# A third kind of pass, for 129 to 176 rows, in a mixture-of-experts kernel

**Profile.** The page is one execution under the profiler, slowest core; times in us unless marked ns, Lnnn a source line. Parts: engine busy times, 40 slices in busy tenths (PEclk is TensorE's granted clock), DMA queues, the critical chain, the costliest instruction groups (busy, mean ns, idle before and its releaser), DMA issues. The chain is left out here.

```text
span 2758.5 us, 38851 instructions
## 1 busy us (share of the span) xinstructions
PE 2516.8 (91%) x12088; PEld 1975.1 (72%) x12089; DVE 1686.4 (61%) x2630; ACT 1352.1 (49%) x1830; POOL 268.0 (10%) x360
## 2 busy tenths in 40 slices
PE   6899999988873999999999999999999999994897
PEld 5566777766762777878877878798879988873343
DVE  6566543342335887766778777766766677663553
ACT  3344444452112666655656665656655656552121
POOL 1111011100112000000000000000000000001220
PEclk8999999988885999999999999999999999997899
DMA  3064414433445999876969696966876668674531
GB/s 119 9 211 138 138 54 138 145 105 120 142 76 172 320 360 352 303 255 220 329 251 360 231 342 219 343 220 227 299 261 218 227 224 305 217 270 159 195 136 58
DMA packets 329511, 584.05 MB, mean 212 GB/s; under 512 B 17464, under 2 KB 106040, under 8 KB 329376
## 3 DMA queue, kind: packets, MB, share of 16 engines
q1 hardware_dynamic: 302720, 497.88, 51.8%
q0 software_dynamic: 16192, 47.11, 5.4%
q10 hardware_dynamic: 10528, 38.15, 4.0%
HBM read 496.53 MB, written 86.56 MB: 211 GB/s over the span
## 5 line engine op out<-in xcount | busy, mean ns | idle before, releaser
L1574 DVE TENSOR_TENSOR e_lo<-e_raw,e_hi 128x2048 fp32r<-128x2048 f32 x346 | 790.5, 2286 | 183.6 <-ACT e_hi L1404 183.2
L1404 ACT ACTIVATE e_hi<-e_raw 128x2048 fp32r<-128x2048 f32 x346 | 659.9, 1912 | 186.8 <-PE e_prod L1342 90.7
L1302 PE MATMUL e_prod<-e_xT,e_hi 128*128 128x448 f32 x1456 | 485.4, 384 | 1.8 <-ACT e_y L1431 1.7
L1304 PE MATMUL e_prod<-e_xT,e_lo 128*128 128x224 f32 x1664 | 410.5, 267 | 0.0
L1280 PE MATMUL e_prod<-e_hi,e_xT 128*128 128x512 f32 x1216 | 399.3, 400 | 1.1 <-issue 1.1
L1304 PEld LDWEIGHTS e_prod<-e_xT,e_lo 128*128 128x128 f32 x1664 | 326.5, 196 | 6.1 <-issue 2.1
L1302 PEld LDWEIGHTS e_prod<-e_xT,e_hi 128*128 128x128 f32 x1456 | 283.4, 195 | 21.0 <-ACT e_y L1431 5.0
L1280 PEld LDWEIGHTS e_prod<-e_hi,e_xT 128*128 128x128 f32 x1216 | 232.3, 191 | 57.0 <-issue 3.7
L1280 PE MATMUL e_prod<-e_lo,e_xT 128*128 128x512 f32 x608 | 243.1, 400 | 0.0
L1342 PE MATMUL e_prod<-e_hi,e_act_hi 128*128 128x512 f32 x568 | 229.6, 404 | 0.0
L1342 PE MATMUL e_prod<-e_hi,e_act_lo 128*128 128x512 f32 x568 | 224.1, 394 | 0.0
(11 more groups left out here) (303 smaller groups left out, 3734.8 us busy)
## 6 DMA issues: line engine op xcount, KB each, us to landing
e_raw<-in_w_e_dram SPq DMA_DIRECT2D x384, 1024.0 KB, 9.5
scratch_y<-m_zeros SPq DMA_DIRECT2D x23, 2048.0 KB, 10.4
scratch_y<-e_y ACTq DMA_DIRECT2D x32, 512.0 KB, 8.1
m_w_raw<-in_w_in_dram SPq DMA_DIRECT2D x24, 512.0 KB, 4.4
scratch_y<-e_y ACTq DMA_DIRECT2D x13, 384.0 KB, 9.6
m_prob<-in_x_dram SPq DMA_DIRECT2D x8, 512.0 KB, 3.9
m_w_raw<-in_w_out_dram SPq DMA_DIRECT2D x8, 512.0 KB, 4.2
m_kT<-in_x_dram SPq DMA_DIRECT2D x8, 512.0 KB, 4.1
```

Source lines behind the costliest of these rows:

```text
L1302: nc.tensor.matmul(out[:, :, 0:BR], w_hi[:, k, cols], xT[:, kk, :, :], start=kk == 0, stop=False)
L1304: ins = nc.tensor.matmul(out[:, 1, 0:BR], w_lo[:, k, cols], xT[:, kk, 0, :], start=False, stop=False)
L1404: nc.scalar.activation(hi[c % (AHEAD + 1)][:, :, :], raw[c % RAW][:, :, :], ACT.Copy).then_inc(s("hi"), 1)
L1574: nc.vector.tensor_tensor(lo[slot][:, :, :], raw[c % RAW][:, :, :], hi[slot][:, :, :].bitcast(F32), ALU.subtract).then_inc(s("lo"), 1)
```

**Starting point.**

| | before |
|---|---|
| time, median of 3 runs | 2760.22 us (2757.28 to 2761.31) |
| the profiled execution | 2760.14 us |
| its span | 2758.5 us |
| mean granted TensorE clock | 0.946 |
| PE busy | 2516.8 us (91%) |
| PE weight loads busy | 1975.1 us (72%) |
| VectorE (DVE) busy | 1686.4 us (61%) |
| ScalarE (ACT) busy | 1352.1 us (49%) |
| HBM traffic over the span | 211 GB/s |

**Computes.**

```python
h = xb @ w1[e] + b1[e]                       # (rows, 1024) @ (1024, 2048), f32
glu = jnp.minimum(h[..., ::2], 7.0)
lin = jnp.clip(h[..., 1::2], -7.0, 7.0)
act = glu * jax.nn.sigmoid(1.702 * glu) * (lin + 1.0)
y = act @ w2[e] + b2[e]                      # (rows, 1024) @ (1024, 1024), f32
```

**Change tried.** A constant `NARROW = P + P * 3 // 8`, 176, is added. The body for over 128 rows takes the number of columns `m` as an argument on TensorE, ScalarE and VectorE, and is built twice on each of them: with 224 for passes of over 176 rows and with 176 for those of 129 to 176. The first product, the sums, the features and the splits of the activations work on `m` columns. The second product, the weights' loads and splits, the gather and the transposes of the rows are as before. A second branch, inside the one on 128 rows, chooses between the two.

```diff
+        NARROW = P + P * 3 // 8
...
-            def up_two(p, c):
+            def up_two(p, c, m):
...
-                                nc.tensor.matmul(out[:, :, 0:BR], w_hi[:, k, cols], xT[:, kk, :, :],
+                                nc.tensor.matmul(out[:, :, 0:m], w_hi[:, k, cols], xT[:, kk, :, 0:m],
                                                  start=kk == 0, stop=False)
-                            ins = nc.tensor.matmul(out[:, 1, 0:BR], w_lo[:, k, cols], xT[:, kk, 0, :],
+                            ins = nc.tensor.matmul(out[:, 1, 0:m], w_lo[:, k, cols], xT[:, kk, 0, 0:m],
                                                    start=False, stop=False)
...
                     with pe.If(rows > P):
-                        body_two()
+                        with pe.If(rows > NARROW):
+                            body_two(BR)
+                        with pe.Else():
+                            body_two(NARROW)
...
-                            nc.scalar.activation(part[f % 2][:, v, :], prod[f % 3][:, v, WF:WF + BR], ACT.Identity,
+                            nc.scalar.activation(part[f % 2][:, v, 0:m], prod[f % 3][:, v, WF:WF + m], ACT.Identity,
...
-                        nc.vector.tensor_tensor(h[f % 2][:, :, :], prod[f % 3][:, :, 0:BR], part[f % 2][:, :, :],
+                        nc.vector.tensor_tensor(h[f % 2][:, :, 0:m], prod[f % 3][:, :, 0:m], part[f % 2][:, :, 0:m],
                                                 ALU.add).then_inc(s("h"), 1)
...
                             if big:
-                                body_two()
+                                with dve.If(rows > NARROW):
+                                    body_two(BR)
+                                with dve.Else():
+                                    body_two(NARROW)
```

More of the change, by code:

```diff
@@ L1301, in up_two @@
                             if not last:
-                                nc.tensor.matmul(out[:, :, 0:BR], w_hi[:, k, cols], xT[:, kk, :, :],
+                                nc.tensor.matmul(out[:, :, 0:m], w_hi[:, k, cols], xT[:, kk, :, 0:m],
                                                  start=kk == 0, stop=False)
-                            ins = nc.tensor.matmul(out[:, 1, 0:BR], w_lo[:, k, cols], xT[:, kk, 0, :],
+                            ins = nc.tensor.matmul(out[:, 1, 0:m], w_lo[:, k, cols], xT[:, kk, 0, 0:m],
                                                    start=False, stop=False)
                             if last:
-                                ins = nc.tensor.matmul(out[:, :, 0:BR], w_hi[:, k, cols], xT[:, kk, :, :],
+                                ins = nc.tensor.matmul(out[:, :, 0:m], w_hi[:, k, cols], xT[:, kk, :, 0:m],
                                                        start=False, stop=True)
@@ L1375, in body_one, with body_two @@
                     pe.sem_inc(s("first_pair"), G1)
-                def body_two():
+                def body_two(m):
                     pe.wait_ge(s("xT"), PB * p + PB + 1)
                     for c in range(2 * G1):
-                        up_two(p, c)
+                        up_two(p, c, m)
                     turn(p + 1, 0)
@@ L1476, in sigmoid @@
                         act.wait_ge(s("h"), NF * p + f + 1)
-                        nc.scalar.activation(sig[f % 2][:, 0:BR], h[f % 2][:, 0, :], ACT.Sigmoid, scale=ALPHA
+                        nc.scalar.activation(sig[f % 2][:, 0:m], h[f % 2][:, 0, 0:m], ACT.Sigmoid, scale=ALPHA
                                              ).then_inc(s("sig_two"), 1)
@@ L1481, in high_act @@
                         act.wait_ge(s("act_in"), NF * p + f + 1)
-                        nc.scalar.activation(act_hi[:, f, 0:BR], act_in[f % 2][:, 0:BR], ACT.Copy).then_inc(s("act_hi_two"), 1)
+                        nc.scalar.activation(act_hi[:, f, 0:m], act_in[f % 2][:, 0:m], ACT.Copy).then_inc(s("act_hi_two"), 1)
                     nc.scalar.activation(warm[:, :], ident[:, 0:1], ACT.Sigmoid).then_inc(s("warm"), 1)
@@ L1523, in _ @@
                             if big:
-                                body_two()
+                                with act.If(rows > NARROW):
+                                    body_two(BR)
+                                with act.Else():
+                                    body_two(NARROW)
                             else:
@@ L1626, in body_one, with body_two @@
                         dve.sem_inc(s(name), NF)
-                def body_two():
+                def body_two(m):
                     def sums(f):
                         dve.wait_ge(s("part"), 2 * (NF * p + f) + 2)
-                        nc.vector.tensor_tensor(h[f % 2][:, :, :], prod[f % 3][:, :, 0:BR], part[f % 2][:, :, :],
+                        nc.vector.tensor_tensor(h[f % 2][:, :, 0:m], prod[f % 3][:, :, 0:m], part[f % 2][:, :, 0:m],
                                                 ALU.add).then_inc(s("h"), 1)
                         dve.wait_ge(s("h"), NF * p + f + 1)
-                        nc.vector.tensor_scalar(lin[:, 0:BR], h[f % 2][:, 1, :], LIMIT + 1, 1 - LIMIT,
+                        nc.vector.tensor_scalar(lin[:, 0:m], h[f % 2][:, 1, 0:m], LIMIT + 1, 1 - LIMIT,
                                                 ALU.min, ALU.max).then_inc(s("lin_two"), 1)
@@ L1639, in features @@
                         dve.wait_ge(s("sig_two"), NF * p + f + 1)
-                        nc.vector.scalar_tensor_tensor(glu[:, 0:BR], h[f % 2][:, 0, :], LIMIT, sig[f % 2][:, 0:BR],
+                        nc.vector.scalar_tensor_tensor(glu[:, 0:m], h[f % 2][:, 0, 0:m], LIMIT, sig[f % 2][:, 0:m],
                                                        ALU.min, ALU.mult).then_inc(s("glu_two"), 1)
@@ L1643, in features @@
                         dve.wait_ge(s("lin_two"), NF * p + f + 1)
-                        nc.vector.scalar_tensor_tensor(act_in[f % 2][:, 0:BR], glu[:, 0:BR], GLU_TOP, lin[:, 0:BR],
+                        nc.vector.scalar_tensor_tensor(act_in[f % 2][:, 0:m], glu[:, 0:m], GLU_TOP, lin[:, 0:m],
                                                        ALU.min, ALU.mult).then_inc(s("act_in"), 1)
@@ L1648, in low_act @@
                         dve.wait_ge(s("act_hi_two"), NF * p + f + 1)
-                        nc.vector.tensor_tensor(act_lo[:, f, 0:BR], act_in[f % 2][:, 0:BR],
-                                                act_hi[:, f, 0:BR].bitcast(F32), ALU.subtract).then_inc(s("act_two"), 1)
+                        nc.vector.tensor_tensor(act_lo[:, f, 0:m], act_in[f % 2][:, 0:m],
+                                                act_hi[:, f, 0:m].bitcast(F32), ALU.subtract).then_inc(s("act_two"), 1)
                     low(p, 3)
```

**Estimate beforehand.** TensorE was taken as the limit in passes of over 128 rows. 11 passes x 8.0 = 88 us saved, less some 4 us for branches and code, gave 2760 - 84 = 2676 us, with 2642 to 2718 holding it 8 times in 10.

**Effect.** The kernel now needs 2.6% more time.

| | before | after |
|---|---|---|
| time, median of 4 runs | 2760.49 us (2757.28 to 2761.31) | 2831.11 us (2814.52 to 2846.40) |
| the profiled execution | 2760.14 us | 2814.52 us |
| its span | 2758.5 us | 2812.9 us |
| PE busy | 2516.8 us (91%) | 2493.5 us (89%) |
| instruction packets, whole program | 41 + 30 | 111 + 31 |

The kernel became 2.6% slower: the ratio is 1.0257, with a 95% interval of 1.0206 to 1.0309. The runs of after also scatter over 32 us, those of before over 4 us. The profiled execution of after is the fastest of its four, so it shows 54 us of the 71.

A forecast was written before the change was run, and what follows sets the result against it.

The forecast's parts named there:

- The code and the branches cost 4 us: Over the whole kernel, one more branch in each pass and code further apart would cost some 4 us.
- the way to the slower side: Only two or three large passes gain, branches and longer code cost 32 passes about 1 us each: 2775 us; slower: 0.03.
- 11 of the 13 large passes have at most 176 rows: Among passes of over 128 rows, 11 of 13 were taken to gain, from a mean of 128 rows.
- 8.0 us saved in each of them: First product of each gaining pass: 128 matmul pairs, 528 columns for 672, save 6.9 to 8.9 us, about 8.0.
- TensorE still bounds, narrowly: In gaining passes, 32 pairs take TensorE 8.2 to 8.6 us, while VectorE needs about 7.7.

**Why the prediction was wrong.**

The prediction was 2676 us, faster by 84; measured were 2831 us, slower by 71. **The main cause is TensorE's own code.** The change builds the body for passes of over 128 rows (the large passes), some 760 instructions, a second time inside the loop over the passes, which grows from 1107 to 1870 instructions on TensorE. The loop is then no longer kept on the chip: 77 packets of 16 KB of instructions are fetched between 900 and 2500 us, nearly all of the experts' phase, in place of 6, and between 1100 and 2500 us TensorE stands idle, with no semaphore or data to wait for, for 84.6 us in place of 2.8, up to 10.5 us at a time. With both bodies moving 224 columns, the code without its benefit, the kernel took 2847 us, 89 above before (83 to 129 in single runs); with the second body present but never run, 2826 us, 72 above; with the second body on the other two engines only, 2762 us, 4 above.

Point by point:

- *The code and the branches cost 4 us.* This is the step that failed. It took the price of a longer loop to be that of a branch, for all 32 passes together. Measured: 72 us with the second body never run, 89 us with both bodies of 224 columns, and in the change itself 71 us lost on top of a gain of about 42, which makes 113. Even the way to the slower side, 1 us for each of 32 passes and few passes that gain, had the price too low by a factor of two to three and a half, and its other half did not come true: 8 passes gained, not two or three. The profile of before had a pointer: only 6 instruction packets from 900 to 2500 us, which suggests that the loop was being kept, and so had something to lose.
- *11 of the 13 large passes have at most 176 rows.* They were 8, by the forms of VectorE's sums in the profile after (64 of 352 elements, 40 of 448, 8 a pass). The profile of before couldn't say.
- *8.0 us saved in each of them.* With one body of 176 columns for all 13 passes the kernel took 2690.3 us, so 68 / 13 = 5.2 us. The pair of matmuls (a wide one and a narrow one) was expected to follow its columns from 0.324 to between 0.255 and 0.27 us; it stopped at 0.28. The timeline of after:

```profile
1376.03 0.36 PE L1303 MATMUL e_prod<-e_xT,e_hi 128*128 128x352 f32 x1
...
1376.22 0.25 PE L1305 MATMUL e_prod<-e_xT,e_lo 128*128 128x176 f32 x1
...
1376.31 0.36 PE L1303 MATMUL e_prod<-e_xT,e_hi 128*128 128x352 f32 x1
```

  The wide matmul now takes 0.19 us for 352 columns (0.22 for 448 before), the narrow one 0.09. Each needs its own weight load, two in 0.28 us, and from 1370 to 1395 us weight loads were busy for 24.1 of 25 us; that these loads set the pace is likely but was not tested. VectorE's period, the time of 32 pairs, is then 8.96 us in place of 10.37:

```profile
1378.96 0.53 DVE L1639 TENSOR_TENSOR e_h<-e_prod,e_part 128x352 f32<-128x352 f32 x1 [1.26 <-ACT e_part L1476]
...
1387.92 0.53 DVE L1639 TENSOR_TENSOR e_h<-e_prod,e_part 128x352 f32<-128x352 f32 x1 [1.26 <-ACT e_part L1476]
```

- *TensorE still bounds, narrowly.* This held: VectorE keeps 1.26 us of idle time in each period of the steady part, and the columns alone gained 68 us.

With the two sizes corrected the gain would have been 42 us (8 x 5.2), and the forecast of a faster kernel would still have been wrong: the sign hung on the code alone.

How TensorE's instructions are kept. A kernel with half of the first product built twice, a loop of 1373 instructions, took 2747.7 us with 7 packets: the loop was not fetched again. With the whole first product built twice, 1638 instructions, it was (63 packets, 2824.2 us), and so was the loop of 1870 instructions whose second body is skipped in every pass (46 packets, 2826.3 us). The Trainium skill, in "Runtime: NRT & Kernel Launch", section "Instruction fetch mechanics", says that instructions are refilled in blocks of 16 KiB, that TensorE's store holds 2048 of them, and that "Branching breaks sequential prefetch", a taken branch to code outside the window having to wait for its fetch. The 16 KB packets agree. The waits at the starts of bodies agree with the rule on branches in the longer loops only: the loops of 1107 and 1373 instructions have jumps over hundreds of instructions in their passes too, with waits of 2.8 and 5.1 us from 1100 to 2500 us. Its 2048 isn't borne out as a size for a loop: the one of 1638 was already fetched again. In both, the measurement decides.

What stays open: where between 1373 and 1638 instructions the limit lies, and whether it is one of size alone, as each longer loop also places its code otherwise; why the wait at the end of a large pass is 9 to 10 us at some (most of those of 176 columns, one of 224) and 2.5 to 2.8 us at others (the long one shown coincides with weight loads at about 400 GB/s, but no run kept the two apart); and some 20 us by which TensorE's other matmuls ran slower, of which the lower clock after the seven longest waits makes up about half by the estimate above.

**What to carry to other kernels.**

A specialised copy of a body inside a run-time loop has a price in code that doesn't depend on how often, or whether, it is run. Before adding one, count the loop's instructions on the busiest engine and look at the instruction queues of the profile: if they are nearly silent through the loop, as with 6 packets here, the loop is being kept, and growing it can end that at a step. Specialise only as much as fits; here half of the first product in two forms kept the loop and came out 0.24% faster, the whole of it 2.6% slower.

**What was unexpected of the hardware.**

- Some 760 instructions that are never executed, placed in TensorE's loop, made the kernel 2.5% slower (2826.3 against 2754.6 us, of which the second bodies on the other engines account for about 4 us).
- After a wait of 9.1 us for instructions TensorE's granted clock was half: 1.00 before it, 0.50 in the first 2 us after it and 0.68 in the next 2. With the second body never run, a wait of 4.2 us was followed by 0.81 in 2 us and 0.50 in the next 2.
- Some kernels that fetch code scatter more: 2814 to 2846 us with the change and 2841 to 2887 us with two bodies of 224 columns, against 2757 to 2761 us before. The one whose second body is never run does not (2821 to 2830 us).
- Fewer columns did not pay in proportion: 21% fewer (528 for 672) shortened the pair of matmuls by 14% (0.28 for 0.324 us).
